# A two-block transformer kernel: the first gather of the experts in fp32, routing per row block, eight places for expert weights during nine items

## The chip, the core and the metric

The kernel runs on one core of a Trainium2 chip. A core has five engines with a queue of instructions each: TensorE (PE; its weight loads are shown apart as PEld), VectorE (DVE), ScalarE (ACT), GpSimd (POOL) and SyncE (SP), which here only issues DMAs. They wait for each other through semaphores. SBUF is the core's memory of 128 partitions, PSUM the eight banks that TensorE writes. The metric is the device time of one execution in microseconds.

## What is computed

256 tokens of width 1024, all in fp32. A first hybrid block (attention and a gated delta net), then a second block: latent attention and stick-breaking attention in one mixer, a mixture of experts, a gated per-layer embedding, a final norm. The change is about the experts and what stands right ahead of them:

```python
logits = jnp.dot(xt, w_router) + b_router
top_logit, top_e = lax.top_k(logits, TOP_K)            # 4 of 32 experts for each token
gate = jax.nn.softmax(top_logit, axis=-1)
...
def expert_block(args):
    e, xs = args
    hh = jnp.dot(xs, w_gu[e]) + b_gu[e]                # 1024 x 2048
    glu, lin = jnp.split(hh, 2, axis=-1)
    glu = jnp.minimum(glu, SWIGLU_LIMIT)
    lin = jnp.clip(lin, -SWIGLU_LIMIT, SWIGLU_LIMIT)
    act = glu * jax.nn.sigmoid(SWIGLU_ALPHA * glu) * (lin + 1.0)
    return jnp.dot(act, w_dn[e]) + b_dn[e]             # 1024 x 1024
...
h = h + moe(rmsnorm_2(h, g_moe), ...)
u = rmsnorm_2(h, g_ple)
h = h + jax.nn.sigmoid(u @ w_ple_gate) * (p @ w_ple_proj)
```

## The kernel before

The code is written out for each engine by hand; the order of the instructions is the order of the code, and semaphores (`S[...]`) tie the engines together. Most weights come in pieces of 2 MB that SyncE loads into `ring`, six places of 2 MB.

**The first 31 us.** SyncE issues x, the table of constants `cst` (3032 columns of fp32, 1516 KB) and then the chunks of `w_in` (`load_chunk`). ScalarE and TensorE begin when x and the whole table are there. Each chunk of the first block is split into a high part (ScalarE, L394, in `Moves.split`) and a low part (VectorE, L404); x is normed, turned by TensorE (L476), and copied out as high rows (ScalarE, L506, `turn_high`) and low rows (VectorE, L516, `turn_low`). `stage.end()` is a barrier of four engines (L111). In the first stage ScalarE does both splits ahead of the barrier, VectorE does `turn_low` and then the first split.

**Ahead of the experts.** `block2_pe`, `block2_act`, `block2_dve`. The stick-breaking heads go through `after(h)` (TensorE), a subtraction on VectorE (L1477), an exponential on ScalarE (L1382, `stick_weights`) and `stick_out(h)` (TensorE). The mixing product comes in eight parts (L1209), and VectorE adds them to x (L1491, `add_mixed(half, t)`), where t is one of two blocks of 128 tokens. For each block: a norm (L1725, `root`), `scaled` (L1775, the normed rows `u_tok`), `turn_rows` (TensorE, L1284) and `rows_turned` (VectorE, L1503), the router's logits (L1292). The expert biases `b_gu` are kept as three bf16 parts in `bgp`, made by ScalarE (L1392, L1397, L1400, L1402) and VectorE (L1479, L1497). The per-layer embedding's product has four parts (L1298, `ple_product(0)` to `(3)`). The rows `u_tok` are split into three bf16 parts `ub` (`part(i, t)` on ScalarE, L1731, with remainders on VectorE and GpSimd) so that a gather can be a bf16 product with a matrix of zeros and ones, `pick_s`.

**Routing.** `moe_dve` on VectorE: logits of both blocks (L1796), the four best (L1799 to L1801), one-hot rows `pick` (L1810, L1813), positions in each expert's list by TensorE (L1589 to L1593), then `pick_s` (L1818).

**Experts.** An item is one expert and up to 64 of its tokens; here there are 33 items. For one item TensorE does the bias products (L1606), 32 products for gate and up (L1613) over four chunks of `w_gu`, the gather for the next item (L1600, 48 products), turns (L1627, L1622), the spreading of the item before (L1641), and 16 products (L1633) over two chunks of `w_dn`. `w_used` counts the chunks used. Items 1 and on are a loop on each engine. Item 0 takes its first two chunks from four 1 MB areas (`early`: the tail of `fm`, `va`, `oat`, `ht`), which aren't used afterwards; chunks 2 to 5 of each item always lie in ring places 2 to 5, and chunks 0 and 1 of items 1 and on in places 0 and 1. SyncE sends the loads of an item when `w_used` says that the place's chunk has been used.

## Time and profile before

| | |
|---|---|
| time, median of 3 runs | 1669.09 us (1668.89 to 1671.2) |
| the profiled execution | 1670.47 us, its span 1668.6 us |
| TensorE busy (its weight loads) | 1522.1 us, 91% (885.3) |
| VectorE, ScalarE, GpSimd busy | 528.8, 436.1, 85.4 us |
| DMA | 498.47 MB, mean 299 GB/s over the span |
| granted TensorE clock, mean | 0.978 of full speed |
| products L1613 / L1633 (experts) | 463.5 / 233.9 us busy |
| idle time ahead of L1613, ended by a load of `w_gu` | 43.1 us |
| 2 MB loads of `w_gu`, `w_dn` | 130 and 66, 24.7 and 20.7 us from issue to landing (median) |

"Busy" is the time in which an engine had an instruction running. "Span" is the time from the first to the last instruction of the profiled execution; what lies around it is 1.9 us. A row of the timeline gives the start, the length and the number of like instructions that follow each other, and in brackets the idle time just before and what ended it. An fp32 product shows as two rows of MATMUL (two passes), so x16 is 8 products.

### The profile page before, as it was taken

To read this page: it belongs to the slowest core of one execution; us is meant where nothing else is said; L and a number is where in the kernel's file an instruction comes from. 1 tells how busy PE (TensorE), PEld (TensorE's weight loads), DVE (VectorE), ACT (ScalarE), POOL (GpSimd) and SP (SyncE) were. 2 spreads that over 40 slices of the span, in tenths; PEclk is the share of its full clock that TensorE was granted. 3 is DMA by queue.
4 is the path that set the end of the run, shared out by engine and by line. 5 is a ranking of instruction groups with operands and counts; after the bars stand their busy time and mean duration, and the time that the engine had idled before them with its cause. 6 is when DMAs were issued, how large, how long until landed. Compare 5 with 4: busy or idle time off the path is not lost.

```text
span 1668.6 us, 24359 instructions
## 1 busy us (share of the span) xinstructions
PE 1522.1 (91%) x10035; PEld 885.3 (53%) x10035; DVE 528.8 (32%) x900; ACT 436.1 (26%) x650; POOL 85.4 (5%) x95
## 2 busy tenths in 40 slices
PE   3998897989889998999999999999999999999996
PEld 3985796978676865344434343433434334343435
DVE  4347377456555536121111111111211111111115
ACT  4234455454243355111101111110111101111115
POOL 2003200530000000000000000000000000000000
PEclk9997999999899999999999999999999999999998
DMA  6551361035525175699999999999999999999990
GB/s 221 173 183 48 102 199 54 4 102 202 183 88 177 51 269 213 258 429 429 428 428 428 429 430 429 428 428 428 429 430 427 428 428 429 430 429 428 428 397 25
DMA packets 67827, 498.47 MB, mean 299 GB/s; under 512 B 4504, under 2 KB 6576, under 8 KB 41568
## 3 DMA queue, kind: packets, MB, share of 16 engines
q1 hardware_dynamic: 66336, 494.14, 72.5%
q0 software_dynamic: 1440, 3.60, 0.6%
q8 instruction: 39, 0.64, 0.2%
q14 instruction: 12, 0.10, 0.0%
HBM read 496.67 MB, written 1.05 MB: 298 GB/s over the span
## 4 chain that ended last, share of the span: by engine, by line
PE 47%; DMA 40%; DVE 7%; ACT 2%; issue 1%; SPq 0%; ACTq 0%; DVEq 0%
DMA ring<-in_w_gu_dram 40%; PE ps L315 18%; PE ps L1613 12%; PE ps L1633 3%; PE ps L1906 1%; PE ps L1209 1%; PE ps L327 1%; PE ps L1600 1%; PE ps L335 1%; PE ps L1641 1%; DVE ring_r L404 1%; DMA ring<-in_w_out_dram 1%; PE ps L852 1%; PE ps L834 1%; PE ps L851 1%
## 5 line engine op out<-in xcount | busy, mean ns | idle before, releaser
L1613 PE MATMUL ps<-ring,zb 128*64 128x512 f32 x2080 | 463.5, 595 | 43.1 <-DMA ring<-in_w_gu_dram 43.1
L1613 PEld LDWEIGHTS ps<-ring,zb 128*64 128x64 f32 x2080 | 144.6, 137 | 342.9 <-issue 247.8
L1633 PE MATMUL ps<-ring,extra 128*64 128x512 f32 x1056 | 233.9, 595 | 0.0
L1881 DVE TENSOR_SCALAR extra<-ps 128x512 f32<-128x512 f32 x33 | 22.8, 692 | 592.8 <-PE ps L1613 592.8
L404 DVE TENSOR_TENSOR ring_r<-ring,ring_r 128x4096 fp32r<-128x4096 f32 (+1 forms) x28 | 122.7, 4387 | 108.8 <-ACT ring_r L394 108.5
L315 PE MATMUL ps<-ht_r,ring_r 128*128 128x256 f32 x768 | 140.1, 285 | 8.3 <-POOLq L111 7.9
L1633 PEld LDWEIGHTS ps<-ring,extra 128*64 128x64 f32 x1056 | 73.1, 137 | 137.3 <-issue 137.3
L1758 ACT ACTIVATE extra<-extra 128x512 f32<-128x512 f32 x33 | 20.8, 631 | 475.6 <-DVE extra L1881 475.6
L394 ACT ACTIVATE ring_r<-ring 128x4096 fp32r<-128x4096 f32 (+1 forms) x32 | 115.1, 3598 | 97.0 <-DMA ring<-in_w_in_dram 58.8
L315 PEld LDWEIGHTS ps<-ht_r,ring_r 128*128 128x128 f32 x768 | 121.1, 194 | 8.8 <-DVEq L111 8.8
L1600 PEld LDWEIGHTS ps<-pick_s,fm 128*128 128x128 bf16 x1632 | 101.2, 169 | 27.5 <-issue 27.5
L315 PE MATMUL ps<-ring_r,ht_r 128*128 128x512 f32 (+1 forms) x320 | 103.0, 399 | 12.8 <-DVE zb_r L2372 5.4
L315 PE MATMUL ps<-va_r,ring_r 128*128 128x256 f32 x384 | 109.3, 285 | 0.0
L1600 PE MATMUL ps<-pick_s,fm 128*128 128x64 bf16 x1632 | 104.8, 226 | 0.7 <-DVE pick_s L1818 0.7
L1764 ACT ACTIVATE extra<-ps 128x512 f32<-128x512 f32 x33 | 19.7, 597 | 219.2 <-PE ps L1633 219.2
L315 PEld LDWEIGHTS ps<-ring_r,ht_r 128*128 128x128 f32 x320 | 62.4, 195 | 26.3 <-DVE zb_r L2372 5.8
L315 PEld LDWEIGHTS ps<-va_r,ring_r 128*128 128x128 f32 x384 | 74.4, 194 | 0.0
L1874 DVE TENSOR_SCALAR extra<-pick_s,route 128x128 f32<-128x128 bf16 x66 | 15.9, 284 | 161.2 <-issue 161.2
L1641 PE MATMUL ps<-extra 64*128 64x512 f32 x264 | 65.6, 615 | 0.8 <-ACT extra L1764 0.8
L1758 ACT ACT_TABLE_LOAD x33 | 42.3, 1283 | 9.8 <-DVE wcount L1859 9.2
L399 POOL TENSOR_TENSOR ring_r<-ring,ring_r 128x512 fp32r<-128x512 f32 x32 | 41.7, 1341 | 39.3 <-ACT ring_r L394 39.3
L315 PE MATMUL ps<-ring_r,va_r 128*128 128x512 f32 x96 | 38.0, 395 | 0.0
(463 smaller groups left out, 1651.9 us busy)
## 6 DMA issues: line engine op xcount, KB each, us to landing
ring<-in_w_gu_dram SPq DMA_DIRECT2D x130, 2048.0 KB, 24.7
ring<-in_w_dn_dram SPq DMA_DIRECT2D x66, 2048.0 KB, 20.7
ring<-in_w_in_dram SPq DMA_DIRECT2D x23, 2048.0 KB, 9.6
ring<-in_w_branch_a_dram SPq DMA_DIRECT2D x2, 2048.0 KB, 8.4
ring<-in_w_branch_b_dram SPq DMA_DIRECT2D x2, 2048.0 KB, 7.6
ring<-in_w_out_dram SPq DMA_DIRECT2D x2, 2048.0 KB, 9.0
ring<-in_w_o_dram SPq DMA_DIRECT2D x2, 2048.0 KB, 7.7
ring<-in_w_ple_gate_dram SPq DMA_DIRECT2D x2, 2048.0 KB, 24.8
```

The source lines that it names most:

```text
L315: self.last = self.pe.matmul(ps[r0:r0 + rows, bank_of(u), 0:width], lhs(w, x, j), rhs(w, x, j), start=(j == 0 and i == 0), stop=(j == c.k ...
L327: last = self.pe.matmul(ps[:, b, T * (f % 2):T * (f % 2) + T], w[:, j, P * f:P * f + P], x[:, j, :], start=(j == 0 and m == 0), stop=(j == ...
L394: nc.scalar.activation(high_r, c.flat, ACT.Copy).then_inc(S["split_high"], 1)
L399: last = nc.gpsimd.tensor_tensor(low_r[:, a:a + BANK], c.flat[:, a:a + BANK], high_r[:, a:a + BANK].bitcast(F32), ALU.subtract)
L404: self.eng.tensor_tensor(low_r, c.flat, high_r.bitcast(F32), ALU.subtract).then_inc(S["split_low"], 1)
L1600: last = pe.matmul(ps[:, 7, CAP * k:CAP * k + CAP], ub[:, i // NT, i % NT, k:k + KD * (P - 1) + 1:KD], pick_s[:, i % NT, :], start=(i == 0 ...
L1613: last = pe.matmul(ps[64 * (n % 2):64 * (n % 2) + CAP, 4 + n // 2, :], xst[:, k, :], rows[k % 2][:, BANK * n:BANK * n + BANK], start=False ...
L1633: last = pe.matmul(ps[64 * n:64 * n + CAP, 6, :], act_t[:, j, 64 * c:64 * c + CAP], ring[:, 4 + c, D * j + BANK * n:D * j + BANK * n + BAN ...
L1641: last = pe.matmul(ps[:, 2 * t + n, :], pgt[r, P * t:P * t + P], y_sb[r, :], start=False, stop=False, skip_group_check=True)
L1758: nc.scalar.activation(sig, glu, ACT.Sigmoid, scale=1.702).then_inc(S["sig"], 1)
L1764: nc.scalar.activation(y_sb, ps[:, 6, :], ACT.Copy).then_inc(S["y_sb"], 1)
L1881: nc.vector.tensor_scalar(glu, ps[:, 4, :], 7.0, None, ALU.min).then_inc(S["glu"], 1)
```

## The change

- The table of constants comes in two transfers: x, then 134 columns (`ident`, `small`), then chunk 0 of `w_in`, then the remaining 2898 columns. ScalarE and TensorE begin when x and the 134 columns are there. `small` moves to the second place in the table.
- In the first stage ScalarE does the second split behind the barrier, and VectorE does the first split ahead of the low rows.
- The bias parts are made between the stick-breaking heads: three of ScalarE's four copies and both of VectorE's subtractions.
- VectorE's routing is done per block of 128 tokens (`route_rows(t)`); the second block's sum comes ahead of it. The counts and positions are written to other PSUM places, and two of the four parts of the embedding's product come behind the choice.
- The gather for item 0 is done in fp32 from `u_tok` (`gather_rows`, 16 products). The bf16 parts of the second block are made behind it.
- Expert weights have eight places, the six of the ring and two of `early` areas (two halves of 1 MB each), for chunk q = 6 x item + c at place (q - 54) mod 8, through item 8. Items 1 to 8 are written out on TensorE, and their loads on SyncE; from item 9 on the loops use six places as before.

```diff
@@ constants, loads at the start
+        "small": np.broadcast_to([EPS, P * EPS, 1.0, CAP, 2.0 * CAP, 3.0 * CAP], (P, 6)),
...
             sp.dma_start(xs[:, :, :], I["x"][0].rearrange("(t p) d -> p t d", p=P)).then_inc(S["x_in"], 16)
-            sp.dma_start(cst[:, :], I["const"]).then_inc(S["const_in"], 16)
-            for g in range(before_experts):
+            first = CC["small"][1]
+            sp.dma_start(cst[:, 0:first], I["const"][:, 0:first]).then_inc(S["x_in"], 16)
+            load_chunk(0)
+            sp.dma_start(cst[:, first:], I["const"][:, first:]).then_inc(S["const_in"], 16)
+            for g in range(1, before_experts):
...
@@ bias parts on ScalarE
-            for h in range(5):
-                stick_weights(h)
+            stick_weights(0)
+            stick_weights(1)
+            act.wait_ge(S["p_bias_in"], 64)
+            nc.scalar.activation(bgp[:, :], bgu, ACT.Copy).then_inc(S["bias_part"], 1)
+            stick_weights(2)
+            stick_weights(3)
+            act.wait_ge(S["bias_rest"], 1)
+            nc.scalar.activation(bgp[last_rows, :], bgu_rest[last_rows, :], ACT.Copy).then_inc(S["bias_part"], 1)
+            nc.scalar.activation(bgp[mid_rows, :], bgu_rest[mid_rows, :], ACT.Copy)
+            stick_weights(4)
             mix_out(0, 1)
...
@@ places of the expert weights
+        def place(q):
+            return (q - 6 * UNROLLED) % 8
+        def halves(p):
+            return early[p - 6] if p >= 6 else [ring[:, p, 2048 * k:2048 * k + 2048] for k in range(2)]
+        def loads_before(q):
+            return sum(place(r) == place(q) for r in range(q))
...
@@ the first gather on TensorE
+            def gather_rows():
+                for k in range(KD):
+                    for t in range(NT):
+                        last = pe.matmul(ps[:, 7, CAP * k:CAP * k + CAP], u_tok[:, t, k:k + KD * (P - 1) + 1:KD], pick_rows[:, t, :], start=(t == 0), stop=(t == NT - 1))
+                last.then_inc(S["gathered"], 1)
...
-            pe.wait_ge(S["part"], 3 * NT)
+            pe.wait_ge(S["u_tok"], NT)
             pe.wait_ge(S["pick_s"], 1)
-            gather()
+            gather_rows()
+            ple_product(3)
             pe.wait_ge(S["gated"], 1)
...
-            total = item_count(pe)
-            with pe.Fori(1, total) as it:
+            def item(it, chunk, shift=False):
...
+            for it in range(1, UNROLLED):
+                item(it, lambda c: chunk_there(6 * it + c), it == UNROLLED - 1)
+            total = item_count(pe)
+            with pe.Fori(UNROLLED, total) as it:
...
@@ VectorE
             scaled(0)
-            add_mixed(1, 1).then_inc(S["x_summed"], 1)
+            rows_turned(0)
             dve.wait_ge(S["bias_part"], 3)
             first_rest(0)
+            add_mixed(1, 1).then_inc(S["x_summed"], 1)
+            route_rows(0)
             rows_turned(1)
             scaled(1)
-            first_rest(1)
-            dve.wait_ge(S["rest1"], NT)
-            dve.wait_ge(S["part"], 5)
-            nc.vector.tensor_tensor(rest[:, 1, :], rest[:, 1, :], ub[:, 1, 1], ALU.subtract).then_inc(S["rest2"], 1)
+            route_rows(1).then_inc(S["picked"], 1)
...
@@ loads of the experts
-            for c in range(2, 6):
-                sp.wait_ge(S["w_used"], AHEAD + c + 1)
-                sp.dma_start(*expert_chunk(1, c)).then_inc(S[f"expert_in{c}"], 16)
+            for q in range(8, 6 * UNROLLED + 6):
+                sp.wait_ge(S["w_used"], AHEAD + q - 8 + 1)
+                if q < 6 * UNROLLED and place(q) >= 6:
+                    for k in range(2):
+                        sp.dma_start(*half_chunk(q, k)).then_inc(S[f"early_in{place(q) - 6}"], 16)
+                else:
+                    sp.dma_start(*whole_chunk(q)).then_inc(S[f"expert_in{place(q)}"], 16)
             sp.wait_ge(S["items"], 1)
             total = item_count(sp)
-            with sp.Fori(2, total) as it:
+            with sp.Fori(UNROLLED + 1, total) as it:
```

The order of the instructions follows, before and after, at three places. A row is line, operation, written tile<-read tiles, shape, and how many follow each other.

TensorE from the last mixing product to the turned gates, before:

```order
L1209 MATMUL ps<-ring,ht 128x512 x4
L1292 MATMUL ps<-wr,ht 128x32 x8
L1284 MATMUL ps<-cst,xs 128x128 x8
L1298 MATMUL ps<-fm,extra 128x512 x2
L1292 MATMUL ps<-wr,ht 128x32 x8
L1298 MATMUL ps<-fm,extra 128x512 x6
L1589 MATMUL ps<-route,cst 128x32
L1590 MATMUL ps<-route,cst 128x32
L1591 MATMUL ps<-route,cst 128x32
L1593 MATMUL ps<-cst,route 32x1 x2
L1600 MATMUL ps<-pick_s,fm 128x64 x48
L1649 MATMUL ps<-cst,route 32x128 x2
```

The same place after (lines L1299 embedding's product, L1613 to L1617 positions and counts, L1625 the gather):

```order
L1210 MATMUL ps<-ring,ht 128x512 x4
L1293 MATMUL ps<-wr,ht 128x32 x8
L1285 MATMUL ps<-cst,xs 128x128 x8
L1299 MATMUL ps<-fm,extra 128x512 x2
L1293 MATMUL ps<-wr,ht 128x32 x8
L1299 MATMUL ps<-fm,extra 128x512 x2
L1613 MATMUL ps<-route,cst 128x32
L1614 MATMUL ps<-route,cst 128x32
L1615 MATMUL ps<-route,cst 128x32
L1617 MATMUL ps<-cst,route 32x1 x2
L1299 MATMUL ps<-fm,extra 128x512 x2
L1625 MATMUL ps<-extra,va 128x64 x16
```

Two parts of the embedding's product moved behind positions and counts, one of them behind the gather (not shown), and the gather has 16 products instead of 48.

VectorE from the sums of block 0 to the routing, before:

```order
L1491 SCALAR_TENSOR_TENSOR xs<-ps,ssq,xs 128x512 x6
L1497 TENSOR_TENSOR zb<-zb,bgp 32x2048
L1503 TENSOR_TENSOR ht<-ps,cols 128x4x128 x2
L1772 RECIPROCAL ssq<-rsd 128x1
L1775 SCALAR_TENSOR_TENSOR va<-xs,ssq,fm 128x1024
L1491 SCALAR_TENSOR_TENSOR xs<-ps,ssq,xs 128x512 x2
L1780 TENSOR_TENSOR zb<-va,fm 128x1024
L1503 TENSOR_TENSOR ht<-ps,cols 128x4x128 x2
L1772 RECIPROCAL ssq<-rsd 128x1
L1775 SCALAR_TENSOR_TENSOR va<-xs,ssq,fm 128x1024
L1780 TENSOR_TENSOR zb<-va,fm 128x1024
L1791 TENSOR_TENSOR zb<-zb,fm 128x1024
```

And after (L1840 to L1847 are `route_rows(0)`):

```order
L1497 SCALAR_TENSOR_TENSOR xs<-ps,ssq,xs 128x512 x6
L1825 RECIPROCAL ssq<-rsd 128x1
L1828 SCALAR_TENSOR_TENSOR va<-xs,ssq,fm 128x1024
L1504 TENSOR_TENSOR ht<-ps,cols 128x4x128 x2
L1833 TENSOR_TENSOR zb<-va,fm 128x1024
L1497 SCALAR_TENSOR_TENSOR xs<-ps,ssq,xs 128x512 x2
L1840 SCALAR_TENSOR_TENSOR route<-ps,ssq,brow 128x32
L1841 MAX mx<-route 128x8
L1842 MAX_INDEX ix<-mx,route 128x8
L1843 CAST ixf<-ix 128x8
L1845 TENSOR_SCALAR extra<-cst,ixf 128x32 x4
L1847 TENSOR_REDUCE route<-extra 128x32
```

The subtraction of the bias part is gone from here, the first remainder (L1833) stands ahead of the second block's sum, and the choice of block 0 follows that sum at once.

SyncE's loads of expert weights, after, from the first chunk of item 1 on (before, the early areas are loaded once and the written-out part ends with the four loads of item 1 that wait for `w_used`):

```order
L2035 DMA ring<-in_w_gu_dram 128x4096
L2037 DMA ht<-in_w_dn_dram 128x2048 [waits logits]
L2039 DMA fm<-in_w_dn_dram 128x2048 [waits ple_ps]
L2043 DMA va<-in_w_dn_dram 128x2048 [waits rest1,part,gathered]
L2050 DMA ring<-in_w_gu_dram 128x4096 [waits w_used] x2
L2050 DMA ring<-in_w_dn_dram 128x4096 [waits w_used] x2
L2048 DMA fm<-in_w_gu_dram 128x2048 [waits w_used]
L2048 DMA va<-in_w_gu_dram 128x2048
L2048 DMA oat<-in_w_gu_dram 128x2048 [waits w_used]
L2048 DMA ht<-in_w_gu_dram 128x2048
```

The early areas now hold the last two chunks of item 0, and are loaded again, in halves, in each round of eight.

## Rows read from the trace of the kernel before

**Rows 1.** Timeline of TensorE: start us, length us, instructions [idle before <-releaser].

```profile
695.35 0.60 PE L1606 MATMUL ps<-bgp,bsel 96*64 96x512 bf16 x4
...
831.75 0.60 PE L1606 MATMUL ps<-bgp,bsel 96*64 96x512 bf16 x4
...
871.82 3.65 PE L1613 MATMUL ps<-ring,zb 128*64 128x512 f32 x16 [1.25 <-DMA ring<-in_w_gu_dram]
...
1606.20 3.65 PE L1613 MATMUL ps<-ring,zb 128*64 128x512 f32 x16 [1.24 <-DMA ring<-in_w_gu_dram]
```

**Rows 2.** Windows: busy us of each engine, clock, DMA share, GB/s.

```profile
600.00:605.00 5.00, 5.00 (x33) 4.05 (x32) 1.48 (x4) 4.08 (x7) 0.00 (x0) 1.00 1.02 388
...
688.00:690.00 2.00, 2.00 (x11) 0.83 (x12) 0.00 (x0) 0.38 (x1) 0.00 (x0) 1.00 0.28 115
```

**Rows 3.** Timeline of SyncE's queue, loads of expert weights.

```profile
656.49 0.33 SPq L1978 DMA_DIRECT2D fm<-in_w_gu_dram  x1
...
657.34 0.43 SPq L1983 DMA_DIRECT2D ht<-in_w_gu_dram  x1
...
692.13 3.76 SPq L1986 DMA_DIRECT2D ring<-in_w_dn_dram  x2
```

**Rows 4.** Timeline of TensorE, item 0.

```profile
665.38 0.62 PE L1606 MATMUL ps<-bgp,bsel 96*64 96x512 bf16 x4
...
688.44 7.09 PE L1633 MATMUL ps<-ring,extra 128*64 128x512 f32 x32
```

**Rows 5.** Timeline of TensorE, router to first gather.

```profile
639.79 1.87 PE L1292 MATMUL ps<-wr,ht 128*128 128x32 f32 x16
645.39 1.97 PE L1284 MATMUL ps<-cst,xs 128*128 128x128 f32 x8 [3.74 <-DVE xs L1491]
...
651.07 5.40 PE L1298 MATMUL ps<-fm,extra 128*128 128x512 f32 x12
659.83 0.41 PE L1589 MATMUL ps<-route,cst 128*128 128x32 f32 x2 [3.37 <-DVE route L1813]
...
661.62 3.08 PE L1600 MATMUL ps<-pick_s,fm 128*128 128x64 bf16 x48 [0.71 <-DVE pick_s L1818]
```

**Rows 6.** Timeline of VectorE, sums and start of the choice.

```profile
628.72 4.17 DVE L1491 SCALAR_TENSOR_TENSOR xs<-ps,ssq,xs 128x512 f32<-128x512 f32 x6
...
655.67 0.40 DVE L1796 SCALAR_TENSOR_TENSOR route<-ps,ssq,brow 128x32 f32<-128x32 f32 x2
```

**Rows 7.** Timeline of ScalarE, VectorE and GpSimd, bias parts and the load of p.

```profile
639.09 1.91 ACT L1402 ACTIVATE bgp<-zb 32x2048 bf16<-32x2048 f32 x1
...
626.10 2.29 DVE L1479 TENSOR_TENSOR zb<-zb,bgp 96x2048 f32<-96x2048 f32 x1 [4.71 <-ACT bgp L1392]
...
594.38 0.75 POOL L1110 DMA_DIRECT2D fm<-in_p_dram  x1 [5.15 <-PE ps L1194]
```

**Rows 8.** DMA view, 560 to 760 us: KB each, median us to landing.

```profile
fm<-in_w_gu_dram SPq DMA_DIRECT2D x1, 1024.0 KB, 4.7
...
ht<-in_w_gu_dram SPq DMA_DIRECT2D x1, 1024.0 KB, 10.1
...
fm<-in_p_dram POOLq DMA_DIRECT2D x1, 256.0 KB, 12.9
```

**Rows 9.** DMA view, first 12 us.

```profile
xs<-in_x_dram SPq DMA_DIRECT2D x1, 1024.0 KB, 5.3
```

**Rows 10.** Timeline of ScalarE, VectorE and TensorE, first 31 us.

```profile
11.78 1.28 ACT L447 ACT_TABLE_LOAD   x1 [11.78 <-DMA cst<-in_const_dram]
...
18.25 3.62 ACT L394 ACTIVATE ring_r<-ring 128x4096 fp32r<-128x4096 f32 x1 [1.24 <-DMA ring<-in_w_in_dram]
...
22.70 3.23 DVE L516 SCALAR_TENSOR_TENSOR va_r<-ps,cols,ht_r 128x256 fp32r<-128x256 f32 x8 [4.04 <-ACT ht_r L506]
25.84 4.42 DVE L404 TENSOR_TENSOR ring_r<-ring,ring_r 128x4096 fp32r<-128x4096 f32 x1
...
30.40 0.55 PE L315 MATMUL ps<-ht_r,ring_r 128*128 128x256 f32 x1 [7.95 <-POOLq L111]
```

More of the change, by code:

```diff
@@ L18 @@
 AHEAD = 6
+UNROLLED = 9
 SMALL_LOADS = 17
@@ L81, in constants @@
     parts["row"] = np.arange(P)[:, None]
-    parts["small"] = np.broadcast_to([EPS, P * EPS, 1.0, CAP, 2.0 * CAP, 3.0 * CAP], (P, 6))
     parts["bsel"] = (r % NEXP == c[:, :NEXP]) & (r < 3 * NEXP)
@@ L1319, in block2_pe @@
             logits(1)
-            for idx in range(1, 4):
-                ple_product(idx)
+            ple_product(1)
+            moe_pe(pe, ple_product)
         def block2_act(act, stage, moves):
@@ L1618, in ring_rows, with chunk_there @@
                 return [ring[:, c, 2048 * k:2048 * k + 2048] for k in range(2)]
+            def chunk_there(q):
+                p = place(q)
+                n = loads_before(q) + 1
+                if p >= 6:
+                    pe.wait_ge(S[f"early_in{p - 6}"], 32 * n)
+                else:
+                    pe.wait_ge(S[f"expert_in{p}"], 16 * n)
+                return halves(p)
             def turn_gates():
@@ L1843, in moe_dve @@
             last.then_inc(S["gated"], 1)
-            dve.wait_ge(S["counts"], 1)
-            dve_step(nc.vector.tensor_copy(over[:, 7:8], ps[0:NEXP, 1, 0:1]))
+            nc.vector.tensor_tensor(rest[:, 1, :], u_tok[:, 1, :], ub[:, 0, 1], ALU.subtract).then_inc(S["rest1"], 1)
+            dve.wait_ge(S["rest1"], NT)
+            dve.wait_ge(S["part"], 5)
+            nc.vector.tensor_tensor(rest[:, 1, :], rest[:, 1, :], ub[:, 1, 1], ALU.subtract).then_inc(S["rest2"], 1)
             nc.vector.tensor_scalar(over[:, 0:3], con("small", slice(0, NEXP))[:, 3:6], over[:, 7:8], None, ALU.is_lt).then_inc(S["overs"], 1)
@@ L2265, in _ @@
             norm_dve(dve, xs, [(0, D)], oat_tm)
+            moves.split(0)
             dve.wait_ge(S["w_pre_in"], 16)
             turn_low(dve, ht_r, ht_low_r, w_pre)
-            moves.split(0)
             stage.end()
```

157 lines of the change are left out of this document (82 added, 75 removed).

## The prediction

> **What bounds the kernel now.** I read the page first, for what fills each fortieth of the span, then the timelines of TensorE and of the loading queue over the expert loop, then the same timelines backwards to the point where the loads begin to flow, and last the first 31 us. Call a piece of expert weights (2 MB, six per item, 33 items) chunk q, q = 6 x item + c. Times are those of the profiled execution (span 1668.6 us, execution 1670.47 us, median of three 1669.09); all differences are taken on its clock.
>
> TensorE is busy 91% of the span, but the expert loop isn't TensorE's. From 695.35 to 831.75 us it does five items in 136.40 us, 27.28 each, without waiting for data. From then on it waits for chunks: the last-but-two chunk of item 7 (q = 45) lands at 871.82, that of item 32 (q = 195) at 1606.20 [rows 1]. So the queue delivers a chunk in (1606.20 - 871.82) / 150 = 4.896 us and an item in 29.38. The reader is to see that the end is set by a stream: the time at which it begins to flow without a gap, plus the chunks then left, times 4.896. The wait before q = 45 is only 1.25 us, but it stands in every item.
>
> Where does the stream begin? In item 0 the loader sends two chunks, then has no place: in 688 to 690 us DMA is busy 28% while TensorE is fully busy [rows 2]. It goes on at 692.13, when the fifth chunk of item 0 has been used [rows 3]; that load is q = 10, and nothing stops afterwards. A gain anywhere before 692 moves the end one to one; TensorE gains inside the loop are worth nothing (it has 2.10 us of spare in each item).
>
> **The change, part by part.**
>
> 1. *Eight places.* Before, chunks 0 and 1 lie in two places that aren't used again; the stream restarts with q = 10 when chunk 4 has been used. After, the first chunk used frees a place that is loaded again at once: q = 8, 9, 10, 11 are loaded behind chunks 0 to 3. From the bias products at 665.38 chunk 0 takes 0.46 + 3.55 us (two chunks take 7.09) and chunk 4 is done 26.6 us after the start [rows 3, 4]. So four loads of 4.9 us start about 4 us in and fill nearly all of the time to the fifth, and at the point where before restarts with q = 10, after restarts with q = 12. That is 2 x 4.896 = 9.8 us off the end. Is it given back at item 9, where the kernel returns to six places? At that time the loader wants to send q = 60 at 692.1 + 48 x 4.896 = 927.1 (with before's start of item 0), and its place is freed by the first chunk of item 9, at 695.35 + 8 x 27.28 + 4.0 = 917.6. Spare 9.5 us, so no.
>
> 2. *Routing per row block, first gather in fp32.* Before, TensorE stands 3.74 us for the second block's sum, later 3.37 us for the choice, and starts the bf16 gather at 661.62 [rows 5]. VectorE's choice for both blocks stands behind the two remainders of the bf16 parts, and takes from 655.67 to TensorE's first product on it, 659.83: 4.1 us [rows 5, 6]. After, the gather needs no part. I lay TensorE's program out again from the end of the first logits (641.66). The sum of block 1 is there by then: block 0's sum stands at 632.9 [rows 6], and ScalarE, which the last bias copy holds to 641.00 [rows 7], now squares it at once, so that its scale is out at about 634.5; VectorE then does u, the turned rows and the first remainder until 638.6, and its last addition waits only for TensorE's last mixing product (640.7). On TensorE then: turning, 8 passes of 0.117 (1.87 for 16 [rows 5]), 1.0; three ple products before the gather, each 5.40 / 3 = 1.8; logits 1.87; a wait of 0.6 for VectorE, which chooses for block 0 (4.1 / 2 = 2.05) before it moves block 1's rows; positions and counts, 10 passes, 1.2; the gather, 16 products of two passes, 32 x 0.117 = 3.8; the fourth ple product 1.8; gates turned 0.45; 0.4 between them. 641.66 + 16.5 = 658.1 for the bias products, against 665.38. VectorE chooses block 1 by 648.9 and the tokens by 650.9, while TensorE is at its third ple product until 652.0, so it isn't late. Gain 7.3. The fp32 gather was never run: from below it is 3.1, the bf16 gather's own time, from above twice my 3.8, 7.6, since the 8 turns at 645.39, right behind a wait, took 1.97 against 0.94 by passes [rows 5]. I take 3.8 since TensorE has no wait ahead of it now.
>
> 3. *Bias parts moved into the stick-breaking part.* ScalarE gets three copies of 1.91 there, VectorE two subtractions of 2.29. Each copy and subtraction stands in a gap of its engine, between two heads (the prices are those of [rows 7]). But the first copy needs four loads, and p's, issued at 594.38, lands 12.9 us later, at 607.3 [rows 7, 8], some 1.4 us after the exponential ahead of it. The chain is then 607.3, copy to 609.2, subtract to 611.5, two softplus/subtract pairs to 613.4, ScalarE's exponential and copy to 615.9, subtraction to 618.1, and the next `after` result is 1.4 us later than TensorE wants it. Queued behind: the exponentials of heads 4 to 7, and through the last product all the rest. Cost 1.25 us, bounded by 0 (p lands earlier) and 4.6 (both subtractions bare). The fourth copy ends before the sums it stands ahead of are there: nothing.
>
> 4. *Constants in two parts, chunk 0 between.* ScalarE starts at 11.78, when the whole table has landed; x alone lands 5.3 us after its issue, which is the queue's first, so at 6.0 [rows 9, 10]. After, norms are done by 11.7, and chunk 0 decides. It comes 1450 KB earlier on the queue (2898 of the table's 3032 columns, 1516 KB). Between the table's landing and chunk 0's, 2048 KB took 6.5 us; that prices it at 4.6; by the slower pace of the table itself (1516 KB in 5.8 us) at 5.5. I take 4.7: ScalarE's split starts at 13.5 instead of 18.25. Then 3.6 (split), 4.4 (VectorE's half, now first), 3.2 (the eight low rows, whose inputs are ready by then), 0.1: TensorE's products start at 24.9 instead of 30.40, since VectorE no longer waits 4.04 us ahead of its rows and the two orders end with no idle time [rows 10]. Gain 5.4; from below 4.0 (if small loads on the other queue slow chunk 0), from above 6.5. The second split, which ScalarE now does behind the barrier, ends on VectorE at 33, five us before TensorE has used chunk 0. What follows up to the experts runs on its own products and shifts as a whole.
>
> Sum: 9.8 + 7.3 - 1.25 + 5.4 = 21.2 us. 1669.1 - 21.2 = 1647.9.
>
> **The halves.** Chunks in places 6 and 7 go as two transfers of 1 MB: 12 chunks, 24 halves. Three such are in the trace: issued at 656.49 to 657.34, the first landed after 4.7, the third after 10.1 [rows 3, 8], so (0.85 + 10.1 - 4.7) / 2 = 3.1 us each, against 2.45 in the stream. The third's last packets may have come late for another reason; I cost the halves at nothing, because a lone pair's ends are not a stream's pace, and keep 24 x 0.65 = 15.6 as the upper bound.
> The Trainium skill (DMA: Bandwidth & Descriptors, section "Bandwidth") speaks against halves: it has 341 GB/s for 1 MB and 425 for 16 MB. By that estimate a half costs 0.6 us more, 14 us in all, close to the bound from the rows; its table is for transfers issued by GpSimd, these are SyncE's.
>
> **Rivals.**
> A. The halves slow the stream as bounded: 1647.9 + 15.6 = 1663.5. For it the third landing, against it that issues follow each other without a wait and the stream's own chunks hide their ends. 0.07.
> B. Places 6 and 7 give nothing (the loads find the queue busy, or the spare at item 9 isn't there): 1657.7. For it: the spare of 9.5 us needs eight items at 27.28; at 28.5 it is gone. Against it: the gap in item 0. 0.08.
> C. The front gain is smaller: small loads delay chunk 0, or the stick part loses the 4.6. 1651 to 1653. 0.15.
> D. Slower. The eight items written out run slower on TensorE than the loop, because their instructions come through DMA engines that the stream keeps full. Place: items 1 to 8. Each costs x more; beyond the spare of 2.1 us it delays the freeing of places, so 8 (x - 2.1) against a gain of 21.2 and some 1.4 of slack: it decides from x = 4.9 us an item, 1.18 of 27.28; at x = 6 the kernel takes 1677.7. Against it: in 600 to 605 us TensorE runs straight-line code, fully busy, with DMA busy all the time (1.02) [rows 2]. 0.04.
> The Trainium skill (Runtime: NRT & Kernel Launch, section "Instruction fetch mechanics") says fetching runs ahead in sequence and that taken branches break it, which would favour the written-out items; by that x is 0 or below, and the sum is unchanged.
> E. The change does what it says, but something I took as waiting no longer is, as the second block's path is shorter still: 1644. 0.06.
>
> My forecast has 0.60. Its own range is 1644 to 1652. Reaching to C and B, the range for 8 in 10 is 1642 to 1657. A difference under 0.2% (3.3 us) can't be told from none here. Slower: D alone, 0.04. Same: B, C and A together, at once, 0.03. Faster 0.93.
>
> **What would show it.** First product of TensorE near 24.9. ScalarE's first bias copy at about 602 (607.3 less the start's gain), one wait of 1 to 2 us at the seventh `after`. The gather near 648, 3.8 us long. Four loads sent from 4 us after item 0's bias products, each behind one chunk, and a DMA gap of about 3 us before q = 12. TensorE without data waits for 9.8 / 2.1, so some four or five items, longer than to item 6, then the pace 4.896 to the end. Wrong would be: a wait of the loader near item 9, a pace over 4.9 while halves are sent, items 1 to 8 longer than 27.3, or a first product later than 26.5.

## The result, and the profile after

The changed kernel takes 1661.09 us (median of 13 runs, 1657.38 to 1668.12), the kernel before 1674.96 us beside it (13 runs, 1668.89 to 1683.34). The ratio is 0.992, 95% interval 0.9898 to 0.9942. A second set gave 1661.58 against 1674.59 us, ratio 0.9933 (0.9911 to 0.9956). So the change gains 13 to 14 us by the medians, 0.7 to 0.8%; the two intervals reach from 7 to 17 us. The prediction had 21.2, and 1661 lies above its range of 1642 to 1657: the sign was right, the size wrong. The time is 13.2 us above the forecast of 1647.9, but only 7.3 of that is missing gain. The other 5.9 are the kernel before, which took 1674.96 us here and 1669.09 in the three runs that the forecast started from.

The profiled execution spans 1655.6 us against 1668.6, 13.0 less. I cut both at the same points of TensorE's program, so that each term of the sum has its stage:

| stage, TensorE's program | before | after | gain | predicted |
|---|---|---|---|---|
| start to first product | 30.40 | 25.43 | 5.0 | 5.4 |
| to the first mixing product of token half one (no edit in it) | 563.61 | 561.02 | 2.6 | 0 |
| to the first mixing product of half two (stick-breaking heads, bias parts) | 28.78 | 33.00 | -4.2 | -1.25 |
| to the first logits (no edit) | 17.00 | 16.98 | 0.0 | 0 |
| to item 0's bias products (routing, gather) | 25.59 | 24.61 | 1.0 | 7.3 |
| to item 1's bias products | 29.97 | 29.97 | 0.0 | 0 |
| to the first product on the last chunk of `w_gu`, q = 195 (stream) | 910.85 | 903.46 | 7.4 | 9.8 |
| to the end | 62.40 | 61.13 | 1.3 | 0 |

Two terms failed: the routing by 6.3 us, the bias parts by 3.0. The stream fell short by 2.4, the start by 0.4. The stages with an edit give 9.2 of the 13.0 us. The 2.6 and 1.3 us of two stages without an edit can't be put down to the change, as will be seen. This profiled execution (1657.38 us) is also the shortest of the 13; its stages, not its total, are what I go by.

Timeline of the changed kernel (start us, length us, engine, line, operation, tiles, shape, count, [idle before it <- who ended it]), the start:

```profile
6.10 1.06 ACT L448 ACTIVATE extra<-xs 128x1024 f32<-128x1024 f32 x1 [4.10 <-DMA cst<-in_const_dram]
...
14.14 3.62 ACT L395 ACTIVATE ring_r<-ring 128x4096 fp32r<-128x4096 f32 x1 [4.10 <-DMA ring<-in_w_in_dram]
...
17.79 4.42 DVE L405 TENSOR_TENSOR ring_r<-ring,ring_r 128x4096 fp32r<-128x4096 f32 x1 [6.10 <-ACT ring_r L395]
22.13 3.22 DVE L517 SCALAR_TENSOR_TENSOR va_r<-ps,cols,ht_r 128x256 fp32r<-128x256 f32 x8
25.43 0.58 PE L316 MATMUL ps<-ht_r,ring_r 128*128 128x256 f32 x1 [9.95 <-DVEq L112]
```

Chunk 0 lands at 14.14 instead of 18.25 ([rows 10]; I had 13.5), and from there to the first product it takes 11.29 us instead of 12.15. Next the stick-breaking part, ScalarE's first bias copy and TensorE:

```profile
600.85 1.91 ACT L1389 ACTIVATE bgp<-zb 96x2048 bf16<-96x2048 f32 x1 [2.52 <-DMA fm<-in_p_dram]
...
609.42 0.65 PE L1097 MATMUL ps<-oat,va 128*64 128x256 f32 x2
609.90 0.38 PE L1098 MATMUL ps<-oat,va 128*64 128x128 f32 x2
612.86 1.13 PE L1238 MATMUL ps<-extra,cst 128*128 128x256 f32 x2 [2.57 <-DVE oat L1478]
...
614.77 1.12 PE L1097 MATMUL ps<-oat,va 128*64 128x256 f32 x2
```

The wait that I forecast stands in the forecast place, 2.5 us instead of 1.3. But behind it the same pair of products takes 1.12 us, where ahead of it it took 0.65: the wait was followed by a slower clock. And the routing:

```profile
643.51 3.58 PE L1299 MATMUL ps<-fm,extra 128*128 128x512 f32 x4
...
647.90 1.98 PE L1299 MATMUL ps<-fm,extra 128*128 128x512 f32 x4
649.72 7.63 PE L1625 MATMUL ps<-extra,va 128*128 128x64 f32 x32
657.15 3.72 PE L1299 MATMUL ps<-fm,extra 128*128 128x512 f32 x4
...
661.04 0.62 PE L1638 MATMUL ps<-bgp,bsel 96*64 96x512 bf16 x4
...
936.51 0.60 PE L1638 MATMUL ps<-bgp,bsel 96*64 96x512 bf16 x4
948.44 3.65 PE L1645 MATMUL ps<-ring,zb 128*64 128x512 f32 x16 [1.03 <-DMA ring<-in_w_gu_dram]
...
1594.47 3.65 PE L1645 MATMUL ps<-ring,zb 128*64 128x512 f32 x16 [1.25 <-DMA ring<-in_w_gu_dram]
```

The waits of [rows 5] (3.74 and 3.37 us) are gone. But the 32 passes of the gather take 7.63 us, 0.238 each where I had 0.117, and the ple products, 1.98 us per four in one place, take 3.58 and 3.72 in two others. The last rows are item 10: TensorE waits for data for the first time there, at 948.44. Before it was item 7, at 871.82 [rows 1]. Windows of the same trace (busy us of PE, PEld, DVE, ACT, POOL with counts, granted clock, DMA share, GB/s):

```profile
612.00:616.00 4.00, 3.14 (x10) 2.26 (x10) 2.29 (x5) 2.74 (x7) 0.00 (x0) 0.62 0.00 0
...
650.00:654.00 4.00, 4.00 (x18) 4.00 (x19) 3.26 (x11) 0.00 (x0) 0.00 (x0) 0.99 0.50 208
654.00:660.00 6.00, 6.00 (x18) 4.42 (x19) 0.00 (x0) 0.60 (x1) 0.00 (x0) 0.50 0.00 0
...
688.00:690.00 2.00, 2.00 (x12) 0.72 (x10) 0.42 (x2) 0.00 (x0) 0.00 (x0) 1.00 0.60 156
```

In 650 to 654 the gather runs at a granted clock of 0.99 (of 2.4 GHz), and there are 18 passes in 4 us: slow at full clock. So its price isn't the clock's. In 654 to 660 the clock is 0.50 (1.2 GHz). The ple product there pays twice; the rest of the gather doesn't, its passes follow each other by 0.238 us at either level.

### The profile page after: what moved, and what is told of

It is laid out like the page before. It is cut to its first block, busy times and chain, and to the rows that moved or that the text cites. A ratio compares the mean times of both kernels' runs of the same rounds, so it can differ in the third digit from the quotient of the medians.

```text
span 1655.6 us, 24103 instructions
## 1 busy us (share of the span) xinstructions
PE 1524.8 (92%) x10019; PEld 888.6 (54%) x10019; DVE 527.6 (32%) x903; ACT 436.5 (26%) x650; POOL 83.0 (5%) x95
## 4 chain that ended last, share of the span: by engine, by line
PE 51%; DMA 38%; DVE 7%; ACT 2%; issue 2%; DVEq 0%; SPq 0%; ACTq 0%
DMA ring<-in_w_gu_dram 35%; PE ps L316 18%; PE ps L1645 13%; PE ps L1676 4%; PE ps L1962 1%; PE ps L1686 1%; PE ps L328 1%; PE ps L336 1%; PE ps L1210 1%; DMA fm<-in_p_dram 1%; DVE ring_r L405 1%; DMA ring<-in_w_in_dram 1%; PE ps L1632 1%; ACT ring_r L395 1%; DMA ring<-in_w_out_dram 1%
## 5 line engine op out<-in xcount | busy, mean ns | idle before, releaser
L1645 PE MATMUL ps<-ring,zb 128*64 128x512 f32 x1984 | 441.7, 594 | 37.2 <-DMA ring<-in_w_gu_dram 37.2
L1645 PEld LDWEIGHTS ps<-ring,zb 128*64 128x64 f32 x1984 | 138.3, 137 | 321.0 <-issue 238.1
L1676 PE MATMUL ps<-ring,extra 128*64 128x512 f32 x960 | 212.6, 595 | 0.0
L316 PE MATMUL ps<-ht_r,ring_r 128*128 128x256 f32 x768 | 140.4, 285 | 10.3 <-DVEq L112 10.3
L1676 PEld LDWEIGHTS ps<-ring,extra 128*64 128x64 f32 x960 | 66.5, 137 | 124.8 <-issue 124.8
## 6 DMA issues: line engine op xcount, KB each, us to landing
fm<-in_w_gu_dram SPq DMA_DIRECT2D x4, 1024.0 KB, 12.9
```

Source lines behind the costliest of these rows:

```text
L316: self.last = self.pe.matmul(ps[r0:r0 + rows, bank_of(u), 0:width], lhs(w, x, j), rhs(w, x, j), start=(j == 0 and i == 0), stop=(j == c.k ...
L1645: last = pe.matmul(ps[64 * (n % 2):64 * (n % 2) + CAP, 4 + n // 2, :], xst[:, k, :], rows[k % 2][:, BANK * n:BANK * n + BANK], start=False ...
L1676: last = pe.matmul(ps[64 * n:64 * n + CAP, 6, :], act_t[:, j, 64 * c:64 * c + CAP], rows[j // 2][:, at:at + BANK], start=(c == 0 and j == ...
```

## The experiments

Each kernel was profiled once beside the kernel before, the last two in five rounds. The stretch from the first product to the first mixing product, which none of them edits, took between 561.0 and 575.9 us in these executions: more than the whole gain. So I compare stages, not totals of single executions; totals count only in the last two. Stages A to D are, in us: A half one's first mixing product to half two's; B first logits to item 0's bias products; C of this the part from the gather's start; D item 1's bias products to the first product on q = 195, called the last chunk below.

| kernel | one total | A | B | C | D |
|---|---|---|---|---|---|
| before | 1670.47 | 28.78 | 25.59 | 3.76 | 910.85 |
| after | 1657.38 | 33.00 | 24.61 | 11.32 | 903.46 |
| again | 1661.93 | 32.41 | 23.76 | 11.51 | 903.74 |
| perm | 1666.20 | 30.52 | 18.89 | 5.60 | 903.53 |
| bias | 1672.01 | 30.60 | 24.61 | 11.34 | 903.88 |
| halves | 1668.26 | 28.78 | 22.85 | 10.60 | 916.47 |
| one | 1663.38 | 32.29 | 22.92 | 10.66 | 909.12 |
| five | 1671.26 | 32.59 | 25.70 | 10.85 | 901.52 |
| const | 1670.74 | 32.51 | 25.69 | 10.85 | 903.38 |
| back | 1663.65 | 30.42 | 25.46 | 11.51 | 903.34 |
| written | 1671.84 | 32.98 | 24.65 | 11.37 | 911.20 |
| thirteen | 1663.58 | 32.40 | 23.77 | 11.52 | 905.54 |
| after5 | 1662.25 | 32.21 | 22.98 | 10.73 | 903.77 |
| mixfive | 1657.07 | 28.78 | 20.45 | 5.60 | 901.70 |

**again**: the changed kernel, unaltered.

> The changed kernel once more, unaltered, to see which of its losses repeat. If the first gather is slow by its form (an fp32 matrix read in steps of 8 elements as the stationary side), its 32 passes take 7.5 to 7.7 us again, whatever the granted clock of that stretch. If it was the clock alone, another granted clock gives another length, down to 3.8. The wait in the stick-breaking part (2.6 us ahead of the seventh 'after' product) repeats if it comes from p's load.

The gather takes 7.6 us again, and D repeats within 0.3 us. B does so here within 0.9, but over the eight executions with the same code and loads there (after, again, one, five, const, written, thirteen, after5) it is 22.9 to 25.7 us. From item 0's to item 1's bias products, where these eight kernels don't differ either, they take 30.0 to 33.9. The two together are 54.5 to 57.7, against 55.6 before: whether the routing term gave anything at all is not settled by these traces.

**perm**: `scaled` writes u with its columns permuted, and both gathers read 128 contiguous columns instead of every eighth.

```diff
-                        last = pe.matmul(ps[:, 7, CAP * k:CAP * k + CAP], u_tok[:, t, k:k + KD * (P - 1) + 1:KD], pick_rows[:, t, :], ...
+                        last = pe.matmul(ps[:, 7, CAP * k:CAP * k + CAP], u_tok[:, t, P * k:P * k + P], pick_rows[:, t, :], ...
```

> The rows u_tok are written permuted, so that both gathers read 128 neighbouring columns instead of every eighth. Theory (form of the read): the fp32 gather's passes fall from 0.234 us to 0.117, so 32 in 3.8 us at full clock, and what follows comes 3.8 us earlier; VectorE's writes of u_tok may grow from 1.28 us. Rival (clock, or fp32 with 64 columns as such): the gather stays at 7.5 us.

TensorE's timeline of perm:

```profile
662.35 3.68 PE L1625 MATMUL ps<-extra,va 128*128 128x64 f32 x32
665.87 1.94 PE L1299 MATMUL ps<-fm,extra 128*128 128x512 f32 x4
```

And its groups of instructions by line in 640 to 700 us (busy us, mean ns of one | idle before):

```profile
L1632 PE MATMUL ps<-pick_s,fm 128*128 128x64 bf16 x48 | 1.6, 193 | 0.0
```

The 32 passes take 3.68 us, 0.115 each: my price, for another form of the read. The products behind them run at the full clock again (1.94 instead of 3.72). In all eleven executions with the slow gather the granted clock falls to 0.50 while the gather runs, 3 to 6 us after its start and without a wait of TensorE, and the four passes behind it take 3.0 to 3.7 us; in perm and mixfive it doesn't fall there, and they take 1.94. So the clock behind the gather is a second price of the slow gather. C falls from 11.3 to 5.6 us. The bf16 gather of item 1 does the same: 1.6 us for 48 products, where the changed kernel has 3.1, as the kernel before [rows 5]. So in these products reading every eighth column as weights costs twice, in fp32 and in bf16. VectorE pays for the permuted write, 2.13 instead of 1.28 us per block, beside TensorE.

But the step of eight alone isn't the cause. The turns of L1285 read `xs` with the same step, in fp32, and they too load it as weights (a turn loads the matrix that it turns: for the gates, 128 x 32, L1695 shows a weight load of 128 x 32). Weight loads of the changed kernel:

```profile
631.64 0.85 PEld L1285 LDWEIGHTS ps<-cst,xs 128*128 128x128 f32 x7 [0.24 <-issue]
...
649.29 7.87 PEld L1625 LDWEIGHTS ps<-extra,va 128*128 128x128 f32 x32 [0.24 <-issue]
...
660.67 0.15 PEld L1695 LDWEIGHTS ps<-cst,route 128*32 128x32 f32 x1 [0.70 <-issue]
```

The turns' loads follow each other by 0.11 us, the gather's by 0.24. What makes the turn cheap, no run here tests.

The Trainium skill (Advanced Engine Details and Errata, section "SBUF Cachelines") says that reads run at full rate only while successive ones fall in the same line of 16 bytes. A step of eight is 32 bytes in fp32 and 16 in bf16, so no two reads share a line. The two gathers agree, with 7.63 against 3.68 and 3.1 against 1.6 us; the turns, at 0.11 us a pass with a step of 32 bytes, don't.

**bias**: the three loads of `b_gu_2` are counted apart from p's.

```diff
-                pool.dma_start(bgu[...], I["b_gu_2"][0]).then_inc(S["p_bias_in"], 16)
+                pool.dma_start(bgu[...], I["b_gu_2"][0]).then_inc(S["small_in"], 16)
-            act.wait_ge(S["p_bias_in"], 64)
+            act.wait_ge(S["small_in"], 16 * SMALL_LOADS + 48)
```

> The first bias copy waits for the three bias loads alone, and p's load is waited for by TensorE at its turns. Theory (p's load holds up the stick-breaking part): ScalarE's first copy starts right behind the second exponential, the 2.57 us wait ahead of the seventh 'after' goes to under 0.5, and the second half's mixing product starts 3.5 to 4 us earlier. Rival (the copies and subtractions are themselves too long for the gaps): the wait shrinks by less than 1 us.

No wait stands ahead of the first copy, but none stood there in perm either, which keeps the old count. So this run alone shows nothing. In both, p's load lands 10.3 us or less after its issue, where it takes 13.3 to 14.0 in the executions with the wait, and the copy comes 13.2 us after that issue, behind heads that a slow clock delays (below).

**halves**: every whole chunk of the experts goes as two transfers of 1 MB.

> All loads of expert weights go as two halves of 1 MB. Theory (a pair of halves costs about 0.22 us more than a whole chunk: 2.6 us for the 12 pairs of the changed kernel): the pace of the stream in the late items is 5.1 us a chunk instead of 4.896, and the kernel about 35 to 40 us slower. Rival (the 2.6 us were lost otherwise, where the stream starts or at item 9): pace 4.9, time within 3 us of the changed kernel.

The pace from item 12's last landing of gate weights to item 32's is 4.972 us per chunk instead of 4.896: a pair of halves costs 0.077 us, neither the 0.22 expected for this run nor the 2 x 0.65 of my bound. Twelve pairs are 0.9 us. D is 13 us longer, and the kernel not the 35 to 40 us slower that were expected. It also shows A at 28.78, exactly as before, although the bias parts are where the change puts them: p's load, behind halves, lands 9.3 us after its issue instead of 14.0, and nothing waits for it. Where they don't wait, the moved bias parts cost nothing.

**one**, **five**, **thirteen**: `UNROLLED` is 1, 5 and 13 instead of 9.

> The changed kernel with the eight places ended at item 0 (UNROLLED = 1): q = 8 to 11 are still sent behind chunks 0 to 3 of item 0, but q = 12 now waits for the first chunk of item 1 to be used, some 4 us after that item's bias products, about 7 us later than in the changed kernel (687.8 there, with item 1's bias products at 691.0). No item after item 0 is written out, and but for q = 4 and 5 no chunk goes in halves. If the eight places are worth what the loader's restart says, less a loss that comes with the halves and the written-out items (2.4 us of the 9.8 in the changed kernel), the time from item 1's bias products to the last chunk's first product is 903.5 + 7.2 - 2.4 = 908.3 us. Rival: the loss has nothing to do with written-out items or halves (a slower pace of the whole loop): 910.5 or more. Rival: the places are worth nothing: 903.5. The instruction fetches in 700 to 900 us should be back near the 1 packet of before; with the changed kernel they are 10.

> The changed kernel with four written-out items instead of eight (UNROLLED = 5): six pairs of halves instead of twelve, and the return to six places at item 5. If the loss of 2.4 us grows with the written-out items or the halves, half of it comes back: item 1's bias products to the last chunk's first product 902.3 us instead of 903.5. If the loss is made once, at the start or at the return, 903.5 again. The spare at the return is thin: q = 36 is wanted some 114.3 us after item 1's bias products and its place is freed at 4 x 27.28 + 4 = 113.1. If the loader wants it earlier than I think, it waits there, and the time is longer than 903.5 by that wait, with the DMA share under 1.0 near that place.

> Twelve written-out items (UNROLLED = 13), 18 pairs of halves, return to six places at item 13. Four written-out items took 901.5 us from item 1's bias products to the last chunk's first product, eight 903.5. If the loss grows with the number of items, twelve take 905.4. If it is made once, somewhere between item 5 and item 9, 903.5.

In one, q = 12 is sent 4.2 us behind item 1's bias products (694.54 and 690.31 us), in the changed kernel 3.2 ahead of them (687.79 and 691.01): 7.4 us later, and D is 5.7 longer. The difference of 1.8 us is a loss that the changed kernel has and one doesn't. So the eight places do what the prediction said, but for a loss. Four, eight and twelve written-out items give 901.5, 903.5 and 905.5. Counted from q = 12's issue to the last chunk's first product, one takes 904.9 us, five 904.7, after 906.7 and thirteen 908.8: the first four items cost nothing, each further four 2 us. So the expectation for five (902.3, half of the loss back) fell short, all of it came back. The thin return at item 5 shows no cost: D is the shortest there.

**written**: eight items written out, but the six places of the loop from q = 12 on, no halves.

```diff
-            return (q - 6 * UNROLLED) % 8
+            return (q - 6) % 8 if q < 12 else q % 6
```

> Items 1 to 8 written out as in the changed kernel, but with the expert weights in the six places of the loop from q = 12 on (as in run one), so that no chunk behind item 0 goes in halves. It tells the halves' cost from that of the written-out code. Run one took 909.1 us from item 1's bias products to the last chunk's first product, with a loop from item 1 on. If the loss of 2 us against four written-out items comes with the written-out code (its instructions are fetched through the DMA engines), this kernel takes 910.5 to 911.5. If it comes with the halves or with the eight places, 909.1 again. The instruction fetch in 700 to 900 us should be about 10 packets in either case.

D is 911.20, 2.1 us over one: the written-out code costs the stream something, without halves and with the loop's places. How, the trace tells only in part. These are the bytes moved in the 350 us behind q = 12's issue, in one, written, five, after and thirteen, in this order:

```profile
DMA packets 10222, 148.99 MB, mean 426 GB/s; under 512 B 1128, under 2 KB 1128, under 8 KB 1128
DMA packets 10205, 148.78 MB, mean 425 GB/s; under 512 B 1124, under 2 KB 1124, under 8 KB 1124
DMA packets 11098, 149.17 MB, mean 426 GB/s; under 512 B 1225, under 2 KB 1225, under 8 KB 1225
DMA packets 11944, 148.78 MB, mean 425 GB/s; under 512 B 1327, under 2 KB 1327, under 8 KB 1327
DMA packets 12778, 148.52 MB, mean 424 GB/s; under 512 B 1409, under 2 KB 1409, under 8 KB 1409
```

The queue of instructions moved 9 packets, 0.15 MB, in 700 to 900 us in written, none in one. But written is only 0.21 MB behind one, 0.5 us at 428 GB/s, while the last chunk is 2.2 us later, counted from q = 12's issue in each (907.1 against 904.9). So missing bytes explain a quarter. The chunks complete later than the bytes say. A guess: a chunk is complete when the slowest of the DMA engines has its part, and a packet of 16 KB of instructions holds up one engine. It is only argued, since the rows don't tell the engines apart, and five speaks against it in part: 6 such packets in its 350 us (12 in written and after, 16 in thirteen), and no loss. The Trainium skill (DMA: Bandwidth & Descriptors, section "Why a DMA increments its semaphore by 16 and not by 1") says that a transfer's engines finish independently and the semaphore counts them all, which would fit; no run here shows it.

**const**: the table of constants in one transfer ahead of chunk 0, the order of the first stage's work as changed.

> The changed kernel with the table of constants in one transfer again, the order of the first stage's work left as changed. My theory has most of the start's gain (5.0 us: first product 30.40 before, 25.43 after) in the earlier landing of chunk 0, so ScalarE's split is back at about 18.2 and the first product at 29.7 to 30.2; the new order of VectorE's halves is worth 0.2 to 0.7. Rival: the order is worth most of it, and the first product comes at 27 to 28. What follows up to the mixing is code no edit touches, so it shifts with it, but for the granted clock.

```profile
19.27 3.62 ACT L395 ACTIVATE ring_r<-ring 128x4096 fp32r<-128x4096 f32 x1 [2.30 <-DMA ring<-in_w_in_dram]
...
30.56 0.58 PE L316 MATMUL ps<-ht_r,ring_r 128*128 128x256 f32 x1 [8.15 <-DVEq L112]
```

The first product is at 30.56, 11.29 us behind chunk 0's landing, as after. So the whole table ahead costs 5.1 us, by chunk 0's landing alone; the new order saves 0.9 from there (12.15 before), against 0.2 to 0.7 expected. Against the kernel before, the gain of 5.0 is 4.1 of landing and 0.9 of order. That chunk 0 lands 1.0 us later than before under the same loads is within what landings vary: in the twelve executions with the changed start the split begins at 13.60 to 14.91.

**back**: the bias parts at their old places.

> The changed kernel with the bias parts made at their old places (behind the stick-breaking heads, around the sums), the rest as changed. Theory: the wait for p's transfer ahead of the first copy goes, and with it TensorE's 2.57 us wait and the slow products behind it: from the first mixing product of the first half to that of the second 28.8 us, as before, instead of 33.0 and 32.4. In return ScalarE's last copy stands ahead of the squares of block 0 again, so the choice is later: logits to item 0's bias products 27 to 30 us instead of 24.6 and 23.8. Rival: the bias parts were not the cause (clock alone): 32 to 33 again in the first stretch. Rival for the second: TensorE's own work covers the later choice, 24 to 25 us.

No wait for p's load stands in the heads. A is 30.42 and not 28.8, but in its first eighth the granted clock is 0.56, as in perm (0.54) and bias (0.52), which have 30.5 and 30.6; in before and halves it is 1.00 throughout. That is the 1.7 us. B is 25.5, within the changed kernel's own spread. But the table has no column for the stretch between A and B, which takes 18.62 us here and 16.98 to 17.00 in every other execution:

```profile
638.08 1.97 PE L1293 MATMUL ps<-wr,ht 128*128 128x32 f32 x16 [1.48 <-DVE ht L1497]
640.65 1.97 PE L1285 MATMUL ps<-cst,xs 128*128 128x128 f32 x8 [0.60 <-DVE xs L1490]
```

ScalarE's last bias copy holds up block 0's rows, and TensorE waits 1.48 us ahead of the first logits. So in the new order the bias parts' old place costs 1.6 us, less than expected and in another stretch. That is what their move earns, against the 3.4 to 4.2 us that its wait costs.

**after5** and **mixfive**: the changed kernel again, and the same with perm, bias and `UNROLLED = 5` together, five rounds each on one chip.

> The changed kernel unaltered, beside the next one, so that both are compared with the kernel before on the same chip: a ratio of 0.992 to the kernel before (about 1661 against 1675 us). In its trace: a wait of 2 us for p's transfer ahead of the first bias copy, the gather of item 0 at 7.6 us.

> The changed kernel with the three places mended that the runs point to: u is written so that both gathers read 128 contiguous columns (first gather 3.7 instead of 7.6 us, the products behind it at the full clock: 5.7 us less from the gather to item 0's bias products; the second gather 1.5 us less), the bias parts' loads counted on a semaphore apart from p's (no wait ahead of the first bias copy where the clock runs full, 28.8 instead of 32.4 to 33.0 us from the first mixing product of the one half to that of the other), and four written-out items instead of eight (1.9 us less in the expert loop). Together 12 to 13 us less than the changed kernel where all apply: 1649 us against 1661, a ratio to the kernel before of 0.985. Rival: the spread of the stages that no edit touches covers the bias part's, and the chain in item 0 is then bound by another engine, so that 6 to 8 us remain: 0.988.

mixfive takes 1655.83 us (median of 6, 1650.18 to 1668.66), the changed kernel 1661.58 (1660.29 to 1667.73), the kernel before 1674.59 (11 runs). The ratios to before are 0.9893 (0.9859 to 0.9927) and 0.9933 (0.9911 to 0.9956). Its interval lies wholly below 1; against the changed kernel it is about 6 us faster by the medians, but the two intervals overlap. I had 12 to 13, and the rival's 0.988 was nearer. Its stages say why. Its first copy starts at 603.19, without a wait, while p lands only at 591.77 + 13.5 = 605.3, and A is 28.78; the changed kernel beside it, its mixing begun at the same time (591.20 against 591.40), waits 1.84 us and has 32.21. This is the test of the separate count that the run bias didn't give. C is 5.60, D is 901.70. But two things come back:

```profile
642.44 1.97 PE L1293 MATMUL ps<-wr,ht 128*128 128x32 f32 x16 [0.72 <-DVE ht L1504]
644.25 2.86 PE L1299 MATMUL ps<-fm,extra 128*128 128x512 f32 x4
...
648.46 3.73 PE L1299 MATMUL ps<-fm,extra 128*128 128x512 f32 x4
652.02 3.68 PE L1625 MATMUL ps<-extra,va 128*128 128x64 f32 x32
...
672.88 1.57 PE L1632 MATMUL ps<-pick_s,fm 128*128 128x64 bf16 x48
676.00 0.75 PE L1669 MATMUL ps<-cst,extra 128*128 128x128 f32 x4 [1.55 <-DVE extra L1942]
676.68 4.63 PE L1727 MATMUL ps<-cst,extra 32*128 32x512 f32 x8
```

Windows of the same trace:

```profile
646.00:652.00 6.00, 6.00 (x16) 3.25 (x15) 4.57 (x27) 2.08 (x3) 0.00 (x0) 0.50 0.96 400
...
680.00:685.00 5.00, 5.00 (x12) 1.30 (x12) 0.00 (x0) 0.38 (x1) 0.00 (x0) 0.50 0.84 360
```

The second gather, 1.5 us shorter, ends before VectorE has the activation, and TensorE waits 1.55 us: the gain is a wait now. Behind that wait and behind the one of 0.72 us ahead of the second logits the granted clock is 0.50. B is 1.6 us longer than in perm, which is at 0.50 for a shorter part of it. From item 0's to item 1's bias products it takes 33.3 us. Whether the wait of 1.55 us is to blame for that is not shown: the changed kernel, without such a wait, has 30.0 in after, 31.6 in after5 and 33.9 in again, where the clock falls to 0.50 at the same place while TensorE is busy throughout:

```profile
682.00:683.00 1.00, 1.00 (x3) 0.37 (x2) 0.00 (x0) 0.00 (x0) 0.00 (x0) 0.92 1.00 426
683.00:684.00 1.00, 1.00 (x3) 0.44 (x2) 0.00 (x0) 0.00 (x0) 0.00 (x0) 0.50 0.96 410
```

## Why the prediction was wrong, point by point

- **Start, 5.4**: measured 5.0; const shows that chunk 0's landing carries it. The term was right but for the landing, 0.6 us later than I had it.
- **Routing and fp32 gather, 7.3**: measured 1.0. The step that failed is the price of a pass. I took 0.117 us from the turns and the logits for a gather that reads every eighth column; perm shows the difference alone, 3.68 against 7.63 us. The logits' weights lie contiguous. The turns' have the same step of eight, so that row gave no warning: no row of mine had the price of an fp32 product with such weights. My upper bound was 7.6, right to 0.03 us, but by luck: it came from turns behind a wait, which were slow because the clock was 0.50 there, and I took the lower value. A hint was in [rows 5]: 48 bf16 products in 3.08 us are 0.064 each, and perm does them in 0.033; but the granted clock was 0.53 in that row, so it could be read either way. The other 3.5 us are the clock, which the sum took as full throughout: two groups of four ple passes at 3.58 and 3.72 us instead of 1.9 each. The second follows from the slow gather (perm). The first doesn't: it is there in perm, and absent in again. The two together are 7.3 us, 1.0 more than is missing, as the rest came out that much shorter. The layout of the rest held: no wait for the sum, one of 0.72 for VectorE (I had 0.6), for the choice 0.4 us at most. The 1.0 is one execution's; over eight with this code B alone gives -0.1 to 2.7.
- **Bias parts, -1.25**: measured -4.2, and -3.4 to -4.2 in the seven other executions that have the wait. The place and the queue of waits were right. p's load took 14.0 us instead of the 12.9 of [rows 8], which doubled the wait; over the executions it takes 9.3 to 14.0, and what sets it is not shown. Missing was the second price: each execution with a wait of 1.9 to 2.6 us there has a granted clock of 0.79 in the last quarter of the stage, and the six without it have 1.00 there. The wait is 1.9 to 2.6 us of the cost, the clock 1.6 to 1.7.
- **Eight places, 9.8**: measured 7.4. That the stream restarts with q = 12 where it had q = 10, the gap before it (688 to 690 us, DMA share 0.60 against the 0.28 of [rows 2]), the first data wait three items later (four or five were forecast), the eight items at 27.28 us and no wait of the loader at item 9 all came. The step that failed is the pace: the sum took 4.896 throughout. Of the 2.4 us missing, 1.8 come with the written-out items and their halves (after against one, from q = 12's issue), and only with those behind the fourth. The other 0.6 are in one too, and open. By the run halves twelve pairs would cost 0.9, and written, without halves, is 2.2 us over one: together more than the loss. How they share it is open.
- **The halves at nothing, bound 15.6**: 0.9 us. The bound was wide off: the transfers of [rows 3, 8] weren't in a stream. The table of the Trainium skill (DMA: Bandwidth & Descriptors, section "Bandwidth"), by which I estimated 14 us, doesn't carry over to transfers of SyncE that queue behind each other: the run halves decides.
- **Rivals.** D, slower items on TensorE, is refuted: 218.2 us for eight items, 27.28 each. A is refuted by halves: its 1663.5 is the nearest of all forecasts to the measured 1661, by luck. C had the right direction for the front, but only one of its two causes, and its least gain, 16 us, is still above the measured 14. I gave it 0.15 and let only one of its causes come at a time.
- The 2.6 and 1.3 us in unedited stages can't be told from spread. Executions of kernels with the same code differ by 15 us in the first of them, with the granted clock: 0.97 in 300 to 350 us after, 0.86 in perm. The kernel before has one trace there.

## What to carry to other kernels

Price a matmul pass by a row with the same form of weight read and the same kind of pass, not only with the same type and size: in both gathers, weights read with a step of eight cost twice, while turns with that step didn't, and writing the tile permuted once, on an engine with time to spare, is the cheaper side. Where a new wait of some 2 us is put ahead of TensorE, allow for as much again: behind all eight such waits here the clock fell and cost another 1.6 to 1.7 us. And a bound reached by a reason that one then dismisses should still count in the range. Give each consumer a count of its own loads only: a copy that waited for a transfer that it didn't read cost 3 to 4 us.

## What was not expected of the hardware

- In the gathers, fp32 weights of 128 x 128 read with a step of eight elements take 0.238 us a pass, contiguous ones 0.115; bf16 0.065 and 0.033. The 0.238 holds at granted clocks of 1.00 and of 0.50 alike. Turns with fp32 weights at the same step take 0.11.
- During each of the eleven fp32 gathers with that step the granted clock fell to 0.50, 3 to 6 us after the start and without a wait; in the two contiguous ones it didn't fall.
- After waits of TensorE as short as 0.7 us the granted clock was 0.50 for 3 to 7 us in several executions, but not in all: behind the same wait of 0.7 us after5 had 1.00 in 645 to 650 us where mixfive had 0.52.
- Transfers of 1 MB, issued in pairs and queued, ran at 4.972 us for 2 MB, single transfers of 2 MB at 4.896.
- Some 10 packets of instructions (16 KB each) in 200 us, under a stream with a DMA share of 1.01, didn't slow TensorE at all (27.28 us an item). The kernel written, which has them, got its last chunk 2.2 us later than one, which has none; five, with fewer, lost nothing. That the packets are the cause is not shown.
